# Scaling q and k ahead of the first half of the residual's addition

### Which function is being tuned?

```python
h = rms_norm(x, norm_w)
rq, rk, rv, rg, sq, sk, sv, sg = split(h @ w_in)
rq, rk = rotary(rq), rotary(rk)
ro = group_norm(retention(rq, rk, rv)) * ret_norm_w * silu(rg)

# sliding_window_attention
q = rms_norm(sq, q_norm_w)                  # scale_qk in the kernel
k = rms_norm(sk, k_norm_w)
probs = softmax([q k^T / 8 + bias, sink])   # 128 keys back, sink dropped afterwards
so = (probs @ v) * silu(sg)

x = x + concat(ro, so) @ w_out              # the addition: residual in the kernel
```

### What was edited?

In VectorE's program the scaling of q and k of tile f now stands ahead of the first half of the residual's addition of tile t - 1, and the second half follows directly behind the first. Both are present in tiles 1 to 11; tile 0 has no addition, and from tile 12 on there is nothing to scale. No instruction is added, removed or altered, and no semaphore wait is changed.

```diff
                     sum_q(f)
                     sum_k(f)
                 normalize(t)
+                if f < NT:
+                    scale_qk(f)
                 if t > 0:
                     residual(t - 1, 0)
-                if f < NT:
-                    scale_qk(f)
                 if t == 0:
                     for n in pieces_of(1, 0):
                         cast(n)
                 if t > 0:
                     residual(t - 1, 1)
```

### What does the profiler show before the change?

One profiled execution on the slowest core, in us unless ns is written; L12 is line 12 of the kernel. 1 busy time (PEld: TensorE's weight loads), 2 busy tenths in 40 slices (PEclk: granted clock), 3 DMA queues, 4 the chain that ended last, 5 costly groups with the idle time before them and its releaser, 6 DMA issues.

```text
span 340.0 us, 7064 instructions; the slowest of 8 cores (332.1 to 340.0 us)
## 1 busy us (share of the span) xinstructions
PE 281.6 (83%) x1726; PEld 134.3 (39%) x1726; DVE 200.2 (59%) x589; ACT 170.5 (50%) x329; POOL 185.2 (54%) x202
## 2 busy tenths in 40 slices
PE   0765897595649999999999999999999796978655
PEld 0512445241215445444545453544545332324321
DVE  1632774766338485858577685948585552627341
ACT  3430155536335658575666666665655744343520
POOL 2436574184684757483847557575737546263620
PEclk9999999896969999999999999999999967679987
DMA  6999829578997766677847475765627324040231
GB/s 187 272 333 338 254 91 292 176 133 280 278 240 229 176 144 176 156 199 127 227 116 218 126 201 120 227 96 159 145 61 145 90 87 134 22 151 36 62 94 64
DMA packets 64103, 56.61 MB, mean 167 GB/s; under 512 B 45408, under 2 KB 46528, under 8 KB 64064
## 3 DMA queue, kind: packets, MB, share of 16 engines
q1 hardware_dynamic: 64064, 56.16, 61.6%
HBM read 37.14 MB, written 8.39 MB: 134 GB/s over the span
## 4 chain that ended last, share of the span: by engine, by line
PE 51%; DVE 18%; DMA 10%; issue 10%; ACT 4%; POOL 3%; SPq 2%; DVEq 1%; POOLq 0%; ACTq 0%
PE p_b L413 37%; PE p_b L586 8%; DMA s_st<-w_in 4%; DMA s_st<-w_out 4%; PE p_b L491 2%; DVE s_ys L894 2%; DVE s_bst L883 2%; DVE s_par L865 2%; DVE s_xr L924 2%; DVE s_ssq L826 2%; DMA s_xs<-x 2%; DVE s_qkn L836 2%; DVE s_mixed L917 1%; ACT s_xn L654 1%; PE p_b L518 1%
## 5 line engine op out<-in xcount | busy, mean ns | idle before, releaser
L413 PE MATMUL p_b<-s_w_in_bf,s_xT 128*128 128x512 bf16 (+1 forms) x768 | 183.5, 389 | 18.1 <-DVE s_t L813 6.5
L413 PEld LDWEIGHTS p_b<-s_w_in_bf,s_xT 128*128 128x128 bf16 x768 | 73.8, 103 | 99.8 <-issue 47.1
L586 PE MATMUL p_b<-s_w_out_bf,s_mT 128*128 128x512 bf16 x256 | 60.8, 392 | 3.7 <-DMA s_mT<-s_mixed 3.7
L1092 POOL TENSOR_TENSOR s_mixed<-s_ys,s_gates 128x512 bf16<-128x512 f32 x16 | 20.3, 1267 | 63.3 <-ACT s_gates L721 63.3
L735 ACT ACTIVATE s_Pff<-p_b,s_mtmp 128x512 f32<-128x512 f32 x62 | 40.9, 685 | 26.1 <-POOL s_Pbf L1083 26.0
L1083 POOL TENSOR_TENSOR s_Pbf<-s_Pff,s_EBc 128x512 bf16<-128x512 f32 x32 | 39.9, 1268 | 24.1 <-ACT s_Pff L735 24.1
L586 PEld LDWEIGHTS p_b<-s_w_out_bf,s_mT 128*128 128x128 bf16 x256 | 25.5, 100 | 36.4 <-issue 8.3
L1083 POOL TENSOR_TENSOR s_Pbf<-s_Pff,s_EBp 128x512 bf16<-128x512 f32 x30 | 37.5, 1272 | 0.0
L735 ACT ACT_TABLE_LOAD x15 | 19.2, 1283 | 33.8 <-PE p_b L491 33.8
L851 DVE TENSOR_TENSOR s_sT<-p_b,s_par 128x256 bf16<-128x256 f32 x32 | 12.1, 419 | 40.5 <-PE p_b L518 40.5
L1061 POOL TENSOR_SCALAR s_xn<-s_xs,s_ss 128x1024 bf16<-128x1024 f32 x16 | 18.9, 1182 | 21.4 <-ACT s_ss L662 21.4
(11 more groups left out here) (93 smaller groups left out, 337.2 us busy)
## 6 DMA issues: line engine op xcount, KB each, us to landing
s_xs<-x SPq DMA_DIRECT2D x16, 512.0 KB, 5.2
s_xr<-x SPq DMA_DIRECT2D x16, 512.0 KB, 5.4
out<-s_xr SPq DMA_DIRECT2D x32, 256.0 KB, 2.3
s_st<-w_in SPq DMA_DIRECT2D x14, 512.0 KB, 9.6
s_rt<-rope SPq DMA_DIRECT2D x16, 256.0 KB, 5.3
s_st<-w_out SPq DMA_DIRECT2D x6, 512.0 KB, 12.5
s_xr<-w_in SPq DMA_DIRECT2D x5, 512.0 KB, 15.5
s_xr<-w_out SPq DMA_DIRECT2D x2, 512.0 KB, 11.2
```

The source lines that it names most:

```text
L413: ins = pe.matmul(out[:, 0:n], xT[t % NXT][:, c, :], w_in_bf[:, c, c0:c0 + n], start=c == 0, stop=c == 7)
L586: ins = pe.matmul(B_O[hf][:, :], mT[t % 2][:, c, :], w_out_bf[:, c, hf * 512:(hf + 1) * 512], start=c == 0, stop=c == 7)
L1092: pool.tensor_tensor(mixed[:, 0:512], ybuf, gate_r, ALU.mult).then_inc(g_mr, 1)
```

### What were the times without the change?

| what | value |
|---|---|
| median of the runs | 339.82 us (338.38 to 340.01) |
| the profiled execution: its time, span of its slowest core | 341.53 us, 340.0 us (cores from 332.1) |
| busy TensorE / VectorE / GpSimd / ScalarE | 281.6 / 200.2 / 185.2 / 170.5 us |
| chain that ended last | TensorE 51%, VectorE 18%, DMA 10%, issue 10% |
| first-half and second-half additions (L924), 32 | 21.9 us busy, 684 ns each |

### Did it help?

Change in run time: +0.95%.

The kernel became slower: 344.01 us median of 17 runs (340.53 to 345.92) against 340.01 us (338.38 to 341.72, also 17 runs) before. The medians are 4.0 us apart; the ratio is 1.0095 with a 95% interval of 1.0066 to 1.0124, which is about 3.2 us of 340. Ratios here leave out executions in which a die ran at a lower clock or which took over 1.5% more than the kernel's fastest, while medians and extremes are of all runs. The span of the profiled execution is 342.5 us on its slowest core (cores from 329.5).

A forecast was written before the change was run, and what follows sets the result against it. TensorE was taken to be held by VectorE in eleven tiles; eight tiles of 0.52 us (4.2 us) plus 0.2 for the other three, on 339.8 us, gave 344.2 us, slower by 1.3%, range 341.9 to 346.4.

The forecast's parts named there:

- the listed wait of 0.3 us for the q scaling: Steady tile: TensorE waits 0.3 us before the next q/k projection, in eight tiles, 2.4 us in all; it goes.
- the term of 0.52 us a tile: Steady tile: the 0.3 us wait goes, about 0.95 us comes before the attention; the projection starts 0.52 us later.
- 0.2 for the rest: The other three of eleven tiles, estimated at 0 to 0.3 us each, add 0.2 us.
- nothing that absorbs the shift: VectorE's next work waits for this projection and those behind it, so each tile's 0.52 us counts in full.
- The strongest way to a faster kernel: Bank free early enough: eight waits vanish, 339.8 - 2.4 = 337.4 us; chance of faster 0.05.

### Why was the prediction right, and where its sum was off?

The main cause of the loss is the PSUM bank that the first half of the residual's addition frees. The attention of the second key head writes into that bank and stands in TensorE's order ahead of the next q/k projection. With the q and k scalings in front, the addition starts 0.98 us later, TensorE sits idle for 0.85 us ahead of eight attention matmuls, and the projection behind them starts 0.57 us later than before. The measure for this is the time from the start of VectorE's normalisation in tile 2 to its start in tile 11: 140.7 us before, 145.6 us after. With the attention moved out of that bank, the same new order on VectorE lost its wait, and these tiles took 137.1 us. The move by itself did nothing in the old order (140.7 to 140.9 us). So the order is good by itself and bad only through the bank.

**The bound.** The prediction held that TensorE is held by VectorE in a steady tile, and that the listed wait of 0.3 us for the q scaling, in eight tiles, would go. It went, and was replaced by a wait in front of the attention of up to 0.9 us, also eight times, 6.9 us in all.

**The size of one tile.** The prediction put the second half of the attention 1.80 us after the q scaling's start, and the trace has 170.75 to 172.55, 1.80 us. The projection was put at 2.05 us and came at 2.10. So the term of 0.52 us a tile was slightly small: the tiles grew by 0.51 to 0.58 us as a rule and by 0.64 and 0.74 us in two of them. What lies above 0.52, some 0.5 us in all, is not shown to come through the bank. The same two tiles are the longest with the addition put between the scalings of q and k (16.0 and 16.1 against 15.9 us), and with the attention out of the bank tiles of 15.35 to 15.49 us stand beside others of 15.2 to 15.3. In the longest tile after, the normalisation lasts 1.37 us to the start of the q scaling instead of 1.28; what delays it stays open.

**The dose.** With the addition put between the scaling of q and those of k, it started 0.61 us after the q scaling instead of 0.98, and tiles 2 to 11 took 142.3 us: 1.6 us lost instead of 4.9. The loss follows the addition's start, as a wait on it must; the q scaling stood first in both.

**The sum.** 4.4 us were forecast: eight tiles of 0.52, and 0.2 for the rest. Tiles 2 to 11 lost 4.9 us: eight tiles gave 4.7 and the last one 0.2. The prediction saw nothing that absorbs the shift; in these tiles that held, behind them it did not.

**The total.** The kernel became slower by 0.95% (0.66 to 1.24%), about 3.2 us, and its median came to 344.0 us where 344.2 was forecast. The agreement to 0.2 us is luck. Nine of the 17 runs took 344.0 to 345.9 us and eight 340.5 to 342.7, so the median stands at the edge of a gap. And two errors partly cancel in it: the tiles lost 0.5 us more than the forecast, and some 1.4 us of their loss came back later. Over 38 executions before and 19 after, the mean span of the cores rose from 334.3 to 337.8 us, 3.4 us instead of 4.9, so that part is no chance of a few draws. In the last tiles, where TensorE's granted clock falls, it fell less often after the change: the step from tile 11 to tile 12 was lengthened by it on 23 of 24 traced cores before and on 8 of 16 after, and the time from tile 11 to tile 15 was 56.9 us in the mean before and 55.2 after. Why the change does this, no run shows. What the prediction left out is this term, and that the time of the slowest core varies by more than the effect: on the traced cores of the two kernels the last four tiles took 52.8 to 59.4 us, and tile 2 began 113.5 to 122.6 us after the start. In all five traced executions the slowest core had the long end (59.3 to 59.4 us), so there a rarer long end saved it nothing; what differed was the beginning of tile 2, at 119.5 to 122.6 us.

The stretch in which the clock falls, in steps of four microseconds, on the changed kernel's slowest core (after the length, the busy time of TensorE; the granted clock third from the end):

```profile
270.00:274.00 4.00, 2.00 (x10) 0.80 (x9) 1.24 (x5) 2.69 (x4) 2.96 (x5) 0.93 0.50 131
274.00:278.00 4.00, 3.32 (x17) 1.28 (x16) 1.50 (x4) 1.23 (x2) 3.43 (x3) 0.50 0.60 114
278.00:282.00 4.00, 4.00 (x14) 1.54 (x13) 3.10 (x14) 2.35 (x5) 0.00 (x0) 0.71 0.32 120
282.00:286.00 4.00, 3.21 (x29) 1.63 (x27) 1.96 (x6) 0.67 (x3) 1.27 (x1) 1.00 0.33 98
```

TensorE was busy for 2.00 of 4 us, then ran at 0.50, the 1.2 GHz level, and came back to 1.00, 2.4 GHz, after a stretch in which it was busy throughout. The Trainium skill, on its page "TensorE: Matmul & The Clock Gate" (Part 1, What's actually happening), says that the gate watches how busy TensorE has been over a window that runs freely and does not start with the kernel. The spread between cores that do the same work, 52 us at 0.97 and 59 us at 0.83 in one execution, agrees with it; no run here shows the window itself.

**The other side.** The strongest way to a faster kernel was said to be a bank that comes free early: the eight waits would vanish, for 337.4 us. The new order with the attention moved out of the addition's bank is that case, and tiles 2 to 11 gained 3.6 us rather than the 2.4 us listed, because a wait counted from a matmul's end is too small. Before, the last attention matmul started at 140.74 and the projection at 141.23, 0.49 us apart, where that run has 214.16 and 214.19, 0.03 us; the row of waits gave 0.29. The Trainium skill's page "Perfetto Trace Analysis" (Tensor Engine Instruction) says that matmul ends are estimated and not observed, which fits. The time of that run fell by only 1.6 us (ratio 0.9953, 0.9916 to 0.9990), again less than its tiles.

### What carries over to other kernels?

Before an operation is moved forward past another, list who waits for the one that is moved back, buffers that it frees included, and where that waiter stands in its engine's order: here such a matmul stood ahead of the one that was to be released sooner. A wait that isn't listed is no sign of slack: the addition ended 0.14 us before the matmul that needs its bank, so its whole delay of 0.98 us came through, less the 0.46 us or so that TensorE had lost at the projection before. And read the effect of a local change from the tiles that it touches: their times repeated within 0.5 us, while the kernel's time varied by 3 to 5 us. What the tiles lose need not arrive at the end in full: here 1.4 of 4.9 us came back in a later stage.

### What did the runs show of the hardware that was not expected?

With all eight cores at work, the granted clock stayed at 1.00 through the 137 to 146 us from tile 2 to tile 11, on every core of the eight profiled executions, and fell in the last tiles, to 0.50 in single stretches. There the same four tiles took from 52.8 to 59.4 us on the cores of one execution, a spread larger than the change's whole effect of 4.9 us in the tiles before them. And how often the clock fell there depended on the order of VectorE's work ahead: in the step from tile 11 to tile 12, on 23 of 24 cores before and on 8 of 16 after.
